# First products behind each norm of a two-layer block take unscaled rows, and the norm's factor is applied to their results

### What is the reference?

```python
def rms_norm(x, w):
    y = xf * lax.rsqrt(jnp.mean(xf * xf, axis=-1, keepdims=True) + NORM_EPS)
    return y * w

def second_block(x, ...):
    for l in range(2):
        h = rms_norm(x, norm_mix_w[l])
        x = x + hybrid_mixer(h, w_in[l], ...)   # begins with h @ w_in
        h = rms_norm(x, norm_ffn_w[l])
        x = x + conv_glu_ffn(h, ffn_w_up[l], ...)
    return rms_norm(x, norm_final_w)

def conv_glu_ffn(h, w_up, conv_w, conv_b, w_down):
    u = causal_dwconv(h @ w_up, conv_w, conv_b)  # 1024 -> 5632, three taps along the sequence
    gate, val = u[..., :2816], u[..., 2816:]
    return (jax.nn.silu(gate) * val) @ w_down
```

### What was edited?

The rows `x` themselves, without the norm's factor, are turned in two halves of 512 features (`hR`, `fR`) as soon as each half has its residual, into the second half of `a_hi` and `a_lo`. The products `qkv` 0 to 3 and `up` 0 to 2 (and 3) take them. The scaled rows are turned afterwards, between those products, and all later products take these. For `qkv` 0 to 3 ScalarE applies the factor per row at the read. For `up` 0 to 3 the rows lie along the free dimension: TensorE makes a tile with the factors in each partition (`rrow`), and VectorE multiplies the results in PSUM by it ahead of the convolution's taps. `fT` and `fR` take banks 4 to 7, twice each. In layer 0 the `dn` sums are read in the order 0, 1, 2, 3 instead of 0, 2, 1, 3. The residual of the first block now multiplies in PSUM, and GpSimd's first weight splits of the second block wait for the end of the gathered dot products instead of the norm.

```diff
@@ banks and order in PSUM
+        elif name.endswith(".fT"):
+            b = 4 + i % 4
+        elif name.endswith(".rrow"):
+            b = 7
         else:
+            if i == 0 and name.endswith(".mT"):
+                r = 2
+            if i == 0 and name.endswith(".hR"):
+                r = 0
+def down_order(l):
+    return (0, 2, 1, 3) if l == LAYERS - 1 else (0, 1, 2, 3)
-        add(L + "hT", KD), add(L + "qkv", 8), ...
+        add(L + "hR", KD), add(L + "qkv", 2), add(L + "hT", KD), add(L + "qkv", 6, 2), ...
-        add(L + "mT", 4, 4), add(L + "wo", 4)
-        add(L + "fT", KD), add(L + "up", 2 * FT)
+        add(L + "mT", 4, 4), add(L + "wo", 2)
+        add(L + "fR", 4), add(L + "wo", 2, 2), add(L + "fR", 4, 4)
+        add(L + "up", 2), add(L + "rrow"), add(L + "up", 1, 2), add(L + "fT", KD), add(L + "up", 2 * FT - 3, 3)
@@ TensorE, mixer
+            def rows_updated(half):
+                if l:
+                    for t in range(TT):
+                        wait_read(pe, f"L{l - 1}.dn", 2 * half + t)
+                else:
+                    pe.wait_ge(*read_value("acc", 2 + half))
+                unscaled_turned(L + "hR", half)
+            rows_updated(0)
+            columns_of_rows("w2_qkv", l, [(L + "qkv", 0), (L + "qkv", 1)], [KD, KD], early=True, before_at=1,
+                            before=lambda: rows_updated(1), ready=lambda k: wait_read(pe, L + "hR", k))
             pe.wait_ge(*((S("tile_scaled"), 6) if l else (S("scaled"), 2)))
             for k in range(KD):
                 transposes(L + "hT", k, [xs[:, t, tile(k)] for t in range(TT)])
+            columns_of_rows("w2_qkv", l, [(L + "qkv", 2), (L + "qkv", 3)], [KD, KD])
@@ TensorE, feed-forward
-            columns_of_rows("w2_o", l, [(L + "wo", 2), (L + "wo", 3)], [0, 0])
+            def added(half):
+                for t in range(TT):
+                    wait_read(pe, L + "wo", 2 * half + t)
+                unscaled_turned(L + "fR", half)
+            columns_of_rows("w2_o", l, [(L + "wo", 2), (L + "wo", 3)], [0, 0], early=True, before=lambda: added(0))
...
+            half_features(0, 0)
+            added(1)
+            halves.append((take("w2_up", l), open_(L + "up", 1, early=True)))
+            half_features(1, 0)
+            close(half_features(0, 1))
+            close(half_features(1, 1))
+            pe.wait_ge(S("rinv_ready"), l + 1)
+            o = open_(L + "rrow", 0)
+            for t in range(TT):
+                m = mm(o[:, tile(t)], rinv[:, t:t + 1].to_broadcast([P, P]), ident, t == 0, t == TT - 1)
+            close(m)
+            feature_mm("w2_up", l, L + "up", 2, at=KD)
             pe.wait_ge(S("tile_scaled"), 4 + 4 * l)
             for k in range(KD):
                 transposes(L + "fT", k, [xs[:, t, tile(k)] for t in range(TT)])
+            feature_mm("w2_up", l, L + "up", 3, at=KD)
             down = [open_(L + "dn", n, early=True) for n in range(4)]
@@ ScalarE
+        def unscaled_high(name, half, wcol):
+            for k in range(4 * half, 4 * half + 4):
+                act.wait_ge(psum_filled, turn[(name, k)] + 1)
+                a.reaches(A(a_hi[:, KD + k, :], bank(name, k)[:, 0:SEQ], ACT.Copy, scale=V(wcol, k)), ...)
-            scaled_high(L + "hT", KD, f"mixw{l}")
             for n in range(8):
+                factor = {"scale": rinv[:, n % 2:n % 2 + 1]} if n < 4 else {}
+                read_out(L + "qkv", n, ..., bank(L + "qkv", n), **factor)
+                if n == 1:
+                    scaled_high(L + "hT", KD, f"mixw{l}")
-            norm_tiles(1 + 2 * l, range(4), lambda i: wait_read(act, L + "wo", i))
-            scaled_high(L + "fT", KD, f"ffnw{l}")
+            norm_tiles(1 + 2 * l, range(4), added)    # unscaled_high of fR 0..3 ahead of the first square
+            unscaled_high(L + "fR", 1, f"ffnw{l}")
+            read_out(L + "rrow", 0, dve_junk[:, 0:SEQ], bank(L + "rrow", 0)[:, 0:SEQ])
+                    if c == 0:
+                        act.wait_ge(S("up_scaled"), 4 * l + n + 1)
+                    if n == 2:
+                        scaled_high(L + "fT", KD, f"ffnw{l}")
@@ VectorE
-            residual(L + "wo", range(4))
+            residual(L + "wo", (0, 1))
+            unscaled_low(L + "fR", 0, f"ffnw{l}")
+            residual(L + "wo", (2, 3))
+            unscaled_low(L + "fR", 1, f"ffnw{l}")
             tiles_scaled(1 + 2 * l)
-            scaled_low(L + "fT", range(KD), f"ffnw{l}")
+                    for n_ in (0, 1) if n == 0 else (n,) if n in (2, 3) else ():
+                        wait_filled(dve, L + "up", n_)
+                        if n == 0:
+                            wait_read(dve, L + "rrow", 0)
+                        ps_ = bank(L + "up", n_)[:, 0:SEQ]
+                        v.reaches(T.tensor_tensor(ps_, ps_, dve_junk[:, 0:SEQ], ALU.mult), S("up_scaled"), 4 * l + n_ + 1)
+                    if n == 2:
+                        scaled_low(L + "fT", range(KD), f"ffnw{l}")
@@ GpSimd, first weight splits of the second block
-                pool.wait_ge(S("scaled"), 2)
+                pool.wait_ge(S("pair_dot"), PICKS)
```

More of the change, by code:

```diff
@@ L295, in psum_order @@
         L = f"L{l}."
-        add(L + "hT", KD), add(L + "qkv", 8), add(L + "small", 2), add(L + "xbc", TURN_AFTER)
+        add(L + "hR", KD), add(L + "qkv", 2), add(L + "hT", KD), add(L + "qkv", 6, 2), add(L + "small", 2), add(L + "xbc", TURN_AFTER)
         for m in range(TURN_AFTER, 24):
@@ L314, in psum_order @@
         add(L + "pa", 4), add(L + "yT", 16), add(L + "ps", 2), add(L + "mT", 4), add(L + "ps", 2, 2)
-        add(L + "mT", 4, 4), add(L + "wo", 4)
-        add(L + "fT", KD), add(L + "up", 2 * FT)
-        g.extend((L + "dn", i) for i in DOWN_ORDER)
+        add(L + "mT", 4, 4), add(L + "wo", 2)
+        add(L + "fR", 4), add(L + "wo", 2, 2), add(L + "fR", 4, 4)
+        add(L + "up", 2), add(L + "rrow"), add(L + "up", 1, 2), add(L + "fT", KD), add(L + "up", 2 * FT - 3, 3)
+        g.extend((L + "dn", i) for i in down_order(l))
     return g
 TURN_AFTER = 9
-DOWN_ORDER = (0, 2, 1, 3)
 FILTER_ORDER = [4 * t + 2 * o + j for o in range(2) for t in range(TT) for j in range(2)]
@@ L419, in build @@
     inner_turn = {c: n for n, c in enumerate(c for c, w in enumerate(wplan) if not w[5])}
-    SPLIT_OUT = ("nao", "mT") + tuple(f"L{l}.{n}" for l in range(LAYERS) for n in ("hT", "o", "yT", "mT", "fT"))
+    SPLIT_OUT = ("nao", "mT") + tuple(f"L{l}.{n}" for l in range(LAYERS) for n in ("hR", "hT", "o", "yT", "mT", "fR", "fT"))
     hi_turn = {g: n for n, g in enumerate(g for g in order if g[0] in SPLIT_OUT)}
@@ L843, in columns_of_rows @@
         def columns_of_rows(name, l, outs, srcs, k_parts=4, nk=2, before=None, early=False,
-                            ready=None):
+                            ready=None, before_at=None):
             o = [open_(*g, early=early) for g in outs]
             for kp in range(k_parts):
-                if before and kp == k_parts // 2:
+                if before and kp == (k_parts // 2 if before_at is None else before_at):
                     before()
@@ L861, in columns_of_rows, with feature_mm @@
                 state["turn"] += len(outs)
-        def feature_mm(name, l, out_, i, ready=None):
+        def feature_mm(name, l, out_, i, ready=None, at=0):
             w = take(name, l)
@@ L867, in feature_mm @@
             part = lambda wt, k: w[wt is w_lo][:, k * P:(k + 1) * P]
-            close(product(o[:, 0:SEQ], part, lambda at_, k: at_[:, k, :], 0, KD, False, True, True,
+            close(product(o[:, 0:SEQ], part, lambda at_, k: at_[:, k, :], at, KD, False, True, True,
                           ready))
@@ L1061, in merged_turned, with unscaled_turned @@
                 transposes(name, k, [rows[:, t, tile(k)] for t in range(TT)])
+        def unscaled_turned(name, half):
+            for k in range(4 * half, 4 * half + 4):
+                transposes(name, k, [x[:, t, tile(k)] for t in range(TT)])
         merged_turned("mT", merged, 0, 1)
@@ L1117, in _ @@
                 transposes(L + "hT", k, [xs[:, t, tile(k)] for t in range(TT)])
-            for c in range(4):
+            columns_of_rows("w2_qkv", l, [(L + "qkv", 2), (L + "qkv", 3)], [KD, KD])
+            for c in range(2, 4):
                 columns_of_rows("w2_qkv", l, [(L + "qkv", 2 * c), (L + "qkv", 2 * c + 1)], [0, 0],
-                                ready=None if c else lambda k: wait_read(pe, L + "hT", k))
+                                ready=None if c > 2 else lambda k: wait_read(pe, L + "hT", k))
             w = take("w2_small", l)
@@ L1247, in _, with half_features @@
                             ready=lambda k: wait_read(pe, L + "mT", k))
-            columns_of_rows("w2_o", l, [(L + "wo", 2), (L + "wo", 3)], [0, 0])
+            def added(half):
[3 more added lines that the diff above has]
+            columns_of_rows("w2_o", l, [(L + "wo", 2), (L + "wo", 3)], [0, 0], early=True, before=lambda: added(0))
```

(84 more changed lines are left out.)

### Where does the old version spend its time?

The page is one execution under the profiler, slowest core; times in us unless marked ns, Lnnn a source line. Parts: engine busy times, 40 slices in busy tenths (PEclk is TensorE's granted clock), DMA queues, the critical chain, the costliest instruction groups (busy, mean ns, idle before and its releaser), DMA issues.

```text
span 2299.2 us, 27054 instructions
## 1 busy us (share of the span) xinstructions
PE 2025.8 (88%) x9644; PEld 1490.2 (65%) x9644; DVE 1343.9 (58%) x2728; ACT 1008.7 (44%) x1818; POOL 1039.3 (45%) x844
## 2 busy tenths in 40 slices
PE   7898986878876877787799899999999989998998
PEld 1686665753332333233489777789988977778997
DVE  3676664367666676665426744257762674425776
ACT  2431433432122122222345588555564558855555
POOL 1262444655444444444288557820017855783000
PEclk9899898889999989988899899999999999999999
DMA  9132555479999999999655344545554433554553
GB/s 345 62 128 69 180 177 200 148 296 421 421 421 421 421 421 421 421 421 422 241 173 184 112 150 161 182 148 188 185 170 162 169 125 133 171 181 159 190 185 111
DMA packets 111446, 534.39 MB, mean 232 GB/s; under 512 B 12496, under 2 KB 12880, under 8 KB 77904
## 3 DMA queue, kind: packets, MB, share of 16 engines
q1 hardware_dynamic: 67104, 244.72, 30.8%
q0 software_dynamic: 38720, 275.96, 29.1%
q10 hardware_dynamic: 5488, 11.98, 1.6%
HBM read 531.49 MB, written 1.11 MB: 232 GB/s over the span
## 4 chain that ended last, share of the span: by engine, by line
PE 60%; DMA 23%; ACT 7%; DVE 5%; issue 4%; POOL 1%; ACTq 0%; another core or an unknown queue 0%; DVEq 0%; SPq 0%; POOLq 0%
PE psum L820 59%; DMA pair_rows<-in_peer_uv,arena 10%; DMA wring<-in_peer_uv,arena 6%; DMA arena<-in_peer_uv,arena 5%; ACT w_hi L1297 2%; PE psum L875 2%; ACT arena L1308 1%; ACT arena L1611 1%; POOL w_lo L2579 1%; DMA wring<-in_w_ada 1%; DVE arena L1767 1%; POOL w_lo L2577 1%; DVE dve_junk L1767 0%; ACT arena L1494 0%; ACT arena L1619 0%
## 5 line engine op out<-in xcount | busy, mean ns | idle before, releaser
L2577 POOL TENSOR_TENSOR w_lo<-wring,w_hi 128x512 fp32r<-128x512 f32 x282 | 374.2, 1327 | 610.0 <-ACT w_hi L1297 560.0
L1297 ACT ACTIVATE w_hi<-wring 128x1024 fp32r<-128x1024 f32 (+1 forms) x414 | 434.6, 1053 | 330.1 <-PE psum L820 268.9
L820 PE MATMUL psum<-w_hi,a_hi 128*128 128x512 f32 (+1 forms) x1056 | 423.2, 401 | 34.4 <-POOL w_lo L2579 19.5
L820 PE MATMUL psum<-arena 128*128 128x512 f32 (+7 forms) x1142 | 353.7, 472 | 79.2 <-ACT arena L1494 44.2
L820 PE MATMUL psum<-w_lo,a_hi 128*128 128x512 f32 (+1 forms) x1056 | 412.4, 391 | 0.0
L820 PE MATMUL psum<-w_hi,a_lo 128*128 128x512 f32 (+1 forms) x1056 | 412.1, 390 | 0.0
L2579 POOL TENSOR_TENSOR w_lo<-wring,w_hi 128x512 fp32r<-128x512 f32 x282 | 390.9, 1386 | 0.0
L820 PE MATMUL psum<-a_hi,w_hi 128*128 128x256 f32 x1312 | 380.1, 290 | 10.4 <-POOL w_lo L2579 4.1
L820 PE MATMUL psum<-a_lo,w_hi 128*128 128x256 f32 x1312 | 375.7, 286 | 0.0
L820 PE MATMUL psum<-a_hi,w_lo 128*128 128x256 f32 x1312 | 375.6, 286 | 0.0
L820 PEld LDWEIGHTS psum<-arena 128*128 128x128 f32 (+2 forms) x1142 | 193.3, 208 | 224.6 <-issue 155.0
(11 more groups left out here) (251 smaller groups left out, 2377.9 us busy)
## 6 DMA issues: line engine op xcount, KB each, us to landing
wring<-in_w_up SPq DMA_DIRECT2D x88, 512.0 KB, 3.3
wring<-in_w_xbc SPq DMA_DIRECT2D x48, 512.0 KB, 3.2
wring<-in_w_dn SPq DMA_DIRECT2D x44, 512.0 KB, 3.3
wring<-in_w_adaT SPq DMA_DIRECT2D x32, 512.0 KB, 4.4
wring<-in_w_qkv SPq DMA_DIRECT2D x32, 512.0 KB, 3.5
wring<-in_w_z SPq DMA_DIRECT2D x32, 512.0 KB, 3.2
wring<-in_w_g SPq DMA_DIRECT2D x32, 512.0 KB, 3.3
wring<-in_w_ps SPq DMA_DIRECT2D x32, 512.0 KB, 3.2
```

The source lines that it names most:

```text
L820: mm = lambda o, a, b, start, stop: nc.tensor.matmul(o, a, b, start=start, stop=stop, skip_group_check=True)
L1297: a.reaches(A(w_hi[:, n % SPLIT_RING, 0:width], wring[:, c % RING, 0:width], ACT.Copy), hi_ready, n + 1)
L2577: nc.gpsimd.tensor_tensor(w_lo[:, r, 0:half], wring[:, c % RING, 0:half], w_hi[:, r, 0:half].bitcast(F32), ALU.subtract)
```

### How fast was the old version?

| | before |
|---|---|
| median of 3 runs | 2295.5 us |
| profiled execution | 2300.99 us, span 2299.2 us |
| TensorE busy | 2025.8 us (88%) |
| TensorE weight loads | 1490.2 us (65%) |
| VectorE busy | 1343.9 us (58%) |
| ScalarE busy | 1008.7 us (44%) |
| GpSimd busy | 1039.3 us (45%) |
| mean DMA rate | 232 GB/s |
| mean granted TensorE clock | 0.948 |

### What was predicted before the run?

TensorE was taken to bound these stages except for a hole behind each of four norms; mixer and feed-forward gains of 1.5 + 0.5 + 3 + 1.5 = 6.5 us took 2295.5 to 2289.0 us, range 2280.0 to 2299.0.

### Faster or slower?

Slower: a run takes 0.59% more time than it did.

| | before | after |
|---|---|---|
| median | 2295.62 us (8 runs) | 2309.72 us (8 runs) |
| lowest and highest | 2292.18, 2304.42 us | 2304.84, 2311.19 us |
| ratio, 95% interval | | 1.0059 [1.0047, 1.0071] |
| profiled execution | 2300.99 us, span 2299.2 us | 2310.92 us, span 2308.8 us |

The change makes the kernel 14.1 us slower. The totals of the page after hardly tell why: TensorE is busy for 13.8 us more (2039.6 against 2025.8 us) at the same share.

The account below looks back on a forecast made before the run.

Parts of the forecast that it names:

- The old hole disappears: Ahead of the feed-forward block, holes of 8.2 us (layer 0) and 7.7 us (layer 1); products run about 6 us earlier.
- Two microseconds of new wait at the reused banks: Feed-forward: the last four scaled transposes wait until VectorE has read the first four; estimated 2 us of new wait.
- Sixteen transposes more at each norm, 2.0 us: At each of four norms TensorE gets 16 added transposes, 2.0 us at the fast clock, 8 us in all.
- 3 and 1.5 us gained in the feed-forward stages: Feed-forward blocks: 3 us gained in layer 0, where the slow clock also shortens, and 1.5 us in layer 1.
- Layer 0's clock: Ahead of layer 0's feed-forward block TensorE falls to the slow clock (16 transposes 3.68 us, not 1.97); this shortens.
- The mixer, 1.5 and 0.5 us gained: Ahead of the mixer: layer 0 products start about 5 us earlier, 1.5 gained; layer 1 wins about 3, gives back 2.5.
- The strongest way to the other side: VectorE reaches the banks 5 us later in both layers, added transposes hide behind nothing: 2299 us; slower by over 0.3%: 0.16.

### Why was the prediction wrong?

The prediction was 2289.0 us, 6.5 us faster, with a range of 2280.0 to 2299.0; the kernel takes 2309.72 us, 14.1 us slower. The main cause is one wait of 7.9 us in each layer's feed-forward block. TensorE stands ahead of the second four transposes of the scaled rows, because ScalarE and VectorE read the first four out of their banks only behind all the work on the first three products. With these reads put ahead of that work, and nothing else changed, the kernel takes 2298.16 us, 11.6 us less; in a kernel with the feed-forward part alone the same move takes 13.2 us off (2309.06 to 2295.82). The move leaves a wait of 1.99 us, just what the prediction had put into its sum, and the kernel is then still 9.2 us above the predicted 2289.0. So of the 20.72 us by which the prediction missed, 11.56 are the size of this wait and the other 9.16 are gains in its sum that did not come.

- **The old hole disappears: right.** The prediction let the products run about 6 us earlier ahead of the feed-forward block. In layer 0 the first one follows the last product of the mixer without a gap, where it had come 8.2 us later (waits of 3.35 and 1.15 us around 3.68 us of transposes).
- **Two microseconds of new wait at the reused banks: the step that failed.** The place and the mechanism were named, "the last four wait until VectorE has read the first four", and the size was put at 2 us; it is 7.94 and 7.96 us. The estimate counted VectorE's list alone: three scalings, three pairs of taps of 1.0 us, and the splits. It left out that VectorE first drains 3.49 us of weight splits, that the taps of the third product wait for ScalarE, and that ScalarE has its own list: a table load (1.28 us), a silu (0.42 us) and a weight split (1.04 us) stand between the third product's tap and the first read, and VectorE's next weight split (1.23 us) follows on ScalarE's. The reader that comes second sets the end, and here both engines' lists count in series. With the reads put first the wait is 1.99 us in each layer.
- **The table load: left out of the sum.** The trace has 1.28 us for it, and the silu starts 1.29 us after the load's start. The Trainium skill, "ScalarE: Activation LUTs", section "What ACT_TABLE_LOAD costs", states about 1283 ns for the load and a drain of about 1380 ns beside it. The trace agrees with the first figure. The second does not show: the instruction ahead of the load ends 0.02 us before it (1525.02 + 0.56 against 1525.60), so here the measured 1.3 us in all decide.
- **Sixteen transposes more at each norm, 2.0 us: right in size.** The kernel after has 1.03 to 1.09 us for eight at the fast clock; the eight behind each long wait took 1.97 us, at the slow one.
- **3 and 1.5 us gained in the feed-forward stages: wrong in sign.** They took 5.4 and 5.0 us more. Even with the wait at 1.99 us they were only 1.3 and 1.1 us shorter than before. Moving the fourth product into the wait won nothing (2313.24 us), since the fifth one needs the same reads: the wait shrank to 5.07 us and 2.17 us of it came back ahead of that product.
- **Layer 0's clock: won in part.** The prediction had the slow stretch shorten. Before, the granted clock was 0.50 for the 16 transposes from 1520.84 us and for the products up to about 1530, some 9 us. After, it is 0.52 from 1530.04 to 1536.30 us, 6.3 us behind the long wait: products take 0.41 us each there, and 0.28 us after that, as the two rows of the kernel after show. With the reads moved it is 0.54 over 3.7 us, so a slow stretch is left behind a short wait too.

```profile
1533.94 0.41 PE L833 MATMUL psum<-a_lo,w_hi 128*128 128x256 f32 x1
...
1536.34 0.28 PE L833 MATMUL psum<-a_lo,w_hi 128*128 128x256 f32 x1
```

- **The mixer, 1.5 and 0.5 us gained: not shown by the runs.** With the mixer part alone the kernel takes 2295.45 us, ratio 1.0001 [0.9992, 1.0011]. In the traces of before and after the stage takes 1.0 and 2.1 us more. In layer 1 a hole of 5.6 us is replaced by 4.0 us of transposes and three waits of 1.1 to 1.4 us.
- **The strongest way to the other side was the right one, and priced too low.** It had VectorE reach the banks 5 us later than estimated in both layers, for 2299 us. That is about the lateness measured (the waits are 5.9 and 6.0 us longer than the estimate of 2), though it named VectorE's list and not ScalarE's; but 2 x 5 us were added to a sum that held gains which did not come.

Even with the readers moved, the change at best breaks even (2298.16 us, ratio 1.0008 [0.9999, 1.0018]; the feed-forward part alone 2295.82 us, ratio 1.0009 [0.9999, 1.0018]). About 1 us seems to be won in each feed-forward stage (208.0 us on average over four such stages in two kernels, against 209.0 over four in the two kernels without this part), no more than such a stage scatters between traces. The fillers use the hole up: eight transposes twice ahead of the norm's factor, the factor tile (0.60 us), sixteen transposes of scaled rows (1.03 and 1.61 us) and the 2.0 us wait that is left, 7.3 us in all against holes of 8.2 and 7.7 us.

One part of the loss stays open. The rest of layer 1's mixer took 293.7 and 293.6 us in the two kernels without the feed-forward part, and 296.4 to 298.8 us in the five with it, though none of its instructions changed except for the banks. Each of these figures is from one trace. In the kernel after, two things add up there. A transfer of decay rows lands later, so ScalarE starts on it at 1958.54 instead of 1957.34 us, and TensorE's next wait for a weight split is 1.31 us instead of 0.40; the rows are of the kernel before and of the kernel after.

```profile
1957.34 1.26 ACT L1611 ACTIVATE arena<-dve_junk,small_values 128x128 f32<-128x128 f32 x4
```

```profile
1958.54 1.28 ACT L1678 ACTIVATE arena<-dve_junk,small_values 128x128 f32<-128x128 f32 x4 [1.07 <-DMA dve_junk<-acs_rows]
```

And some 40 us later TensorE's granted clock falls for a stretch. The rows give the window, its length, TensorE's busy time and instructions, the granted clock, the DMA share and GB/s, of before and then of after.

```profile
1998.75:2008.75 10.00, 10.00 (x46) 1.00 0.45 157
```

```profile
1998.78:2008.78 10.00, 10.00 (x33) 0.75 0.41 149
```

The granted clock of that window is 0.75 (partly at 1.2 and partly at 2.4 GHz). Ahead of it TensorE had been idle for 1.72 us (1.71 us before the change, where the clock did not fall). The stretch around it, from that idle time to the next wait for GpSimd, takes 23.34 us at a granted clock of 0.85, where it took 20.07 us at 1.00. Part of this loss comes without the feed-forward part: with the mixer part alone the stretch takes 21.73 us at 0.92, and the kernel before is the only one of the seven with the full clock in it. The late transfer shows in the three kernels that have both parts and in neither kernel with the feed-forward part alone, where the same wait of TensorE is 0.42 and 0.40 us. Why the transfer is later, and why this stage loses the clock, was not tested.

### What carries over to other kernels?

When work is moved into a hole, write down for every buffer that the new work reuses who reads it, and what stands ahead of that read in each reader's list: weight splits, table loads and waits for the other engine included. A result that frees a buffer for the bottleneck engine belongs ahead of the work that nobody waits for yet; here the move of two calls is worth 11.6 us, and swapping the order on the waiting engine nothing. A hole of 8 us is a small prize if the filler adds transposes and scalings of its own: with the reads moved the change is worth nothing that can be measured.

### What did the runs show of the hardware?

- The slow clock does not fall at the same place in every trace. In layer 1 ahead of the feed-forward block 16 transposes took 1.97 us in the profile of before (granted clock 1.00), and 3.68 us (0.50) in the kernel with the mixer part alone, where that stage's instructions are the same. In these two kernels the feed-forward stages took 209.6 and 209.7 us at a mean granted clock of 0.98, and 208.8 and 207.9 us at 0.99. This scatter of 1 to 2 us is as much as several terms of the prediction's sum.
- Splitting the wait of TensorE hardly shortened it: with the fourth product moved in between, 7.94 us became 5.07 and 2.17 us around that product of 2.9 us, whose time had covered the last split rows before.
